# A 64-row score product of the sparse-attention heads contracts all 128 rows

**Profile.** One profiled execution on the slowest core, in us unless ns is written; L12 is line 12 of the kernel. 1 busy time (PEld: TensorE's weight loads), 2 busy tenths in 40 slices (PEclk: granted clock), 3 DMA queues, 4 the chain that ended last, 5 costly groups with the idle time before them and its releaser, 6 DMA issues.

```text
span 784.5 us, 10032 instructions
## 1 busy us (share of the span) xinstructions
PE 685.8 (87%) x3381; PEld 539.3 (69%) x3385; DVE 428.8 (55%) x865; ACT 361.6 (46%) x613; POOL 116.4 (15%) x126
## 2 busy tenths in 40 slices
PE   2999989999999999999999999999279999789800
PEld 2787767867778778787787888785158887666600
DVE  4523755613444545445454333632769998778736
ACT  5434454502333434334343222432649997778614
POOL 9500000000000000002220111422021111000052
PEclk9999999999899999999999999999769999999965
DMA  9832310045120310212103142529679999999662
GB/s 318 235 107 55 108 54 0 2 160 166 40 81 24 95 55 1 81 54 81 54 1 106 43 148 107 174 85 308 238 235 342 328 350 355 349 361 368 232 239 110
DMA packets 87475, 122.60 MB, mean 156 GB/s; under 512 B 8353, under 2 KB 70916, under 8 KB 87428
## 3 DMA queue, kind: packets, MB, share of 16 engines
q1 hardware_dynamic: 79972, 95.25, 36.9%
q0 software_dynamic: 4576, 16.26, 5.9%
q10 hardware_dynamic: 2880, 10.49, 3.3%
HBM read 105.73 MB, written 16.25 MB: 155 GB/s over the span
## 4 chain that ended last, share of the span: by engine, by line
PE 72%; DMA 12%; DVE 7%; issue 3%; ACT 3%; SPq 1%; POOL 0%; ACTq 0%; DVEq 0%; POOLq 0%
PE bank L1654 18%; PE bank L1656 17%; PE bank L1655 17%; PE bank L1777 5%; DMA raw_a<-in_w_exp_up 4%; PE bank L1765 3%; PE bank L1750 3%; DMA raw_c<-in_w_exp_up 3%; DMA raw<-in_w_exp_down 2%; PE bank L1850 2%; DMA raw_b<-in_w_exp_down 2%; PE bank L1745 1%; DVE x L1620 1%; PE bank L1786 1%; DVE m_lo L1422 1%
## 5 line engine op out<-in xcount | busy, mean ns | idle before, releaser
L1654 PE MATMUL bank<-hT_hi,w_hi 128*128 128x512 f32 (+1 forms) x384 | 153.9, 401 | 1.2 <-DVE w_lo L1305 1.2
L1656 PE MATMUL bank<-hT_hi,w_lo 128*128 128x512 f32 (+1 forms) x384 | 150.7, 392 | 0.0
L1655 PE MATMUL bank<-hT_lo,w_hi 128*128 128x512 f32 (+1 forms) x384 | 150.6, 392 | 0.0
L1305 DVE TENSOR_TENSOR w_lo<-raw,w_hi 128x1024 fp32r<-128x1024 f32 (+2 forms) x68 | 81.3, 1195 | 121.9 <-ACT w_hi L953 121.8
L953 ACT ACTIVATE w_hi<-raw 128x1024 fp32r<-128x1024 f32 (+2 forms) x68 | 67.3, 990 | 47.2 <-PE bank L1656 38.3
L1654 PEld LDWEIGHTS bank<-hT_hi,w_hi 128*128 128x128 f32 (+1 forms) x384 | 72.2, 188 | 16.8 <-DVE w_lo L1305 1.4
L1656 PEld LDWEIGHTS bank<-hT_hi,w_lo 128*128 128x128 f32 (+1 forms) x384 | 71.9, 187 | 16.6
L1655 PEld LDWEIGHTS bank<-hT_lo,w_hi 128*128 128x128 f32 (+1 forms) x384 | 72.1, 188 | 15.0
L977 ACT ACTIVATE prob<-prob,negmax 128x128 f32<-128x128 f32 (+1 forms) x80 | 44.9, 562 | 73.6 <-DVE negmax L1264 73.3
L1264 DVE CUSTOM_DVE_ANT_0 prob<-bank,master 128x128 f32<-128x128 f32 (+1 forms) x80 | 39.2, 490 | 67.6 <-PE bank L1745 28.8
L1654 PE MATMUL bank<-m_hi,xT_hi 128*128 128x512 f32 x128 | 54.4, 425 | 12.7 <-DVE xT_lo L1540 8.3
(11 more groups left out here) (312 smaller groups left out, 1314.4 us busy)
## 6 DMA issues: line engine op xcount, KB each, us to landing
raw<-in_w_in SPq DMA_DIRECT2D x22, 1024.0 KB, 6.3
y_dram<-y_sb ACTq DMA_DIRECT2D x16, 512.0 KB, 6.7
raw_c<-in_w_exp_down SPq DMA_DIRECT2D x10, 512.0 KB, 6.9
raw<-in_w_exp_gate SPq DMA_DIRECT2D x9, 512.0 KB, 5.3
raw<-in_w_exp_up SPq DMA_DIRECT2D x9, 512.0 KB, 7.2
raw<-in_cmp_w SPq DMA_DIRECT2D x4, 1024.0 KB, 5.3
raw<-in_w_out SPq DMA_DIRECT2D x4, 1024.0 KB, 5.0
raw_a<-in_w_exp_gate SPq DMA_DIRECT2D x8, 512.0 KB, 5.5
```

Of the source, the lines that this page charges most:

```text
L1305: dve.tensor_tensor(piece_split(w_lo, a), piece_raw(a), piece_split(w_hi, a).bitcast(F32), ALU.subtract).then_inc(lo_done, 1)
L1654: pe.matmul(out_, a_hi, b_hi, start=start, stop=False)
L1655: pe.matmul(out_, a_hi, b_lo, start=False, stop=False)
L1656: return pe.matmul(out_, a_lo, b_hi, start=False, stop=stop)
```

**Old kernel.**

- time, median of 3 (lowest to highest): 787.79 us (786.4 to 787.82)
- profiled execution, first to last instruction: 784.5 us
- TensorE matmuls busy: 685.8 us, 87%
- TensorE weight loads busy: 539.3 us, 69%
- VectorE, ScalarE busy: 428.8 us (55%), 361.6 us (46%)
- DMA moved: 122.60 MB, mean 156 GB/s
- chain that ended last: PE 72%, DMA 12%, DVE 7%, issue 3%, ACT 3%
- L1744, 32 matmuls: 219.5 to 334.3 us
- L1745, 32 matmuls: 219.7 to 334.7 us

**Computes.**

```python
logits_s = (jnp.einsum('bhqd,bqkd->bhqk', q_i, k_g).astype(jnp.float32) * scale
            - slopes[None, :, None, None] * dist_s[:, None])
...
logits = (jnp.einsum('bhnqd,bnkd->bhnqk', qb, k_band).astype(jnp.float32) * scale
          - slopes[:, None, None, None] * diff)
```

**Modification.** The second product contracts all 128 rows, with the same stationary operand as the first; it then adds q_lo k_lo as well, a product of the two low parts. The numbers of matmuls, of weight loads and of moving columns stay.

```diff
@@ -1740,10 +1740,9 @@
                 n = unit_width(u)
                 ps = take_sc(("QK", u))
                 if kind in "sw":
-                    branch, own = "sw".index(kind), slice(HD * (h % 2), HD * (h % 2) + HD)
-                    pe.matmul(ps[:, 0:n], nq2[:, h, P * i:P * i + P], nk_hi[:, branch, 0:n], start=True, stop=False)
-                    pe.matmul(ps[:, 0:n], nq2[own, h, P * i:P * i + P], nk_lo[own, branch, 0:n], start=False,
-                              stop=True).then_inc(sc_done, 1)
+                    branch, q = "sw".index(kind), nq2[:, h, P * i:P * i + P]
+                    pe.matmul(ps[:, 0:n], q, nk_hi[:, branch, 0:n], start=True, stop=False)
+                    pe.matmul(ps[:, 0:n], q, nk_lo[:, branch, 0:n], start=False, stop=True).then_inc(sc_done, 1)
                     return
```

**Outcome.** The edit saved 1.5% of the run time.

The changed kernel takes 774.0 us (median of 6, 771.34 to 776.67) beside 787.1 us for the kernel before (median of 6, 780.03 to 788.54). The ratio is 0.9852, with a 95% interval of 0.9821 to 0.9883: 11.6 us less, between 9.2 and 14.1. The gain is under 2% but clear of the noise. The two medians lie 13.1 us apart, a little more than the ratio says.

What follows compares the result with a forecast made beforehand. The prediction took TensorE to set the pace of the sparse heads, between 219 and 337 us. Savings of 5.8 and 4.8 us made 10.6 us, less about 1 us held back, for 778.2 us, range 775.8 to 782.5.

Steps and rivals of the forecast that it cites:

- the way in: Sparse heads, switch into the second score product: made full height, it adds less to the chain, saving 5.8 us in all.
- the way out: Sparse heads, transposes behind the second score product: 0.15 us less each of 32 times, saving 4.8 us.
- the reserve of 1 us: About 1 us held back from 10.6 us for new waits on ScalarE's exponentials or score banks, and for later stages.
- the later stages keep the gain: After the sparse heads, DMA-paced from 640 us: transfers should start earlier by nearly the whole gain; a new wait could keep a little.
- The strongest rival: Expert weights start no earlier, the DMA-paced stage swallows the gain, kernel stays at about 787.8 us; chance of the same 0.05.
- the step from the sum to the range: Whole kernel: 10.6 us of savings less about 1 us held back, giving 778.2 us, range 775.8 to 782.5.

**Why the prediction of 778.2 us was wrong in its range and right in its mechanism.**

**The main cause.** TensorE sets the pace of the sparse heads, and the kernel lost time there at every change between 128 and 64 contracted rows, because the next weight load did not run behind the matmul before it (at 512 columns it started 0.44 us after the load ahead of it, and 0.12 us once both products had 128 rows). With 32 score products raised from 64 to 128 rows, the stretch from the first sparse score to the first block-sparse one went from 116.72 to 107.25 us, and in second traces of both kernels from 116.72 to 107.26. That is 9.5 of the 11.6 us (9.2 to 14.1) that the timed runs show. In the chain of waits the second products add 5.4 us less and the transposes behind them 4.0 us less. With both products of a unit at 64 rows the stretch was 116.19 us, with the 64-row product put first in its bank 117.35 us, with half of the products raised 111.68 us, and with 128 rows but another stationary operand 107.26 us. So it is the change of height that costs, once on the way in and once on the way out; neither the number of rows by itself nor the shared operand matters.

**Right: the way in.** The prediction put what the second product adds, once it has 128 rows, at 0.11, 0.12, 0.17 and 0.23 us for its four widths, from 0.25, 0.31, 0.37 and 0.42. The changed kernel's chain of waits has these same four values, within 0.01 us. Summed over the stretch they saved 5.4 us of the 5.8 that were forecast.

**Nearly right: the way out.** It expected 0.15 us less in the transposes behind each of the 32 products. Measured were 0.26 to 0.11, 0.37 to 0.22, 0.48 to 0.36 (0.35 mostly) and 0.59 to 0.44 us for one to four transposes: 4.0 us in all, of the 4.8 that were forecast. Part of what both terms lack is lost at the start of the stretch, which comes next.

**Right: the reserve of 1 us.** The way in and the way out added up to 10.6 us, and the prediction held back 1 us of them for new waits, for ScalarE or for score banks among others. The stretch kept 9.5. About 0.8 us of what was lost is at the start of the stretch, where three scores follow each other closely: from the first score's start to the next projection tile it took 2.06 us before and 1.86 us after, where three units at the terms above should have saved about 1 us. The third score waits for VectorE to empty its bank, a wait for a score bank. On the weight loads' row it was 0.25 us before and is 0.73 us now:

```profile
220.71 0.19 PEld L1744 LDWEIGHTS bank<-nk_hi,nq 128*128 128x128 f32 x1 [0.25 <-DVE negmax L1264]
```

```profile
218.01 0.19 PEld L1744 LDWEIGHTS bank<-nk_hi,nq 128*128 128x128 f32 x1 [0.73 <-DVE negmax L1264]
```

**Right in the main: the later stages keep the gain.** The prediction expected the transfers of the expert weights to start earlier by nearly the whole gain. The first is issued at 525.5 us in both traces of the kernel before, and at 514.9 and 516.1 us in those of the changed one. From the first block-sparse score to the end the kernel before took 448.30 and 448.26 us in two traces, and the changed one 450.57 and 448.48. Two of them, first the kernel before and then the changed one, both with a granted clock of 0.93:

```profile
334.64:782.90 448.26, 373.33 (x1799) 294.97 (x1798) 267.36 (x442) 229.01 (x357) 79.41 (x75) 0.93 0.58 203
```

```profile
326.82:775.30 448.48, 372.70 (x1799) 294.54 (x1798) 267.73 (x442) 229.39 (x357) 79.49 (x75) 0.93 0.58 204
```

The strongest rival, that the last, DMA-heavy stage swallows the gain and the kernel stays at 787.8 us, did not happen. But single executions can lose part of it there. From the first block-sparse score to the end the trace with 128 rows and another stationary operand took 453.5 us and the one with half of the products raised 453.8; the two variants whose stretch was not shortened took 449.7 (both products at 64 rows) and 451.5 us (the 64-row product first). Why these differ is not settled.

**Wrong: the step from the sum to the range.** The measured 774.0 us lies 1.8 us under the low end of 775.8. The prediction took its 9.6 us from the single base of 787.79 us, left 2.4 us of room below, and names nothing in that room for the scatter of executions or for a gain beyond its terms. It needed room for both. The measured ratio of 0.9852, put on the same base, would give 776.1 us, inside the range; the rest is a median of 787.1 us for the kernel before in place of 787.79, and two medians that lie 13.1 us apart where the ratio says 11.6. Of those 11.6 us the terms explain 9.5. The scatter of executions is larger than the room was: 781.17 to 791.48 us for the kernel before in one comparison, 771.34 to 776.67 us for the changed one in another. Part of it is TensorE's clock. From 200 to 210 us, ahead of anything that the change touches, the granted clock is 0.66 in one trace of each kernel, 1.00 in the other trace of the changed one and 0.83 in the other of the kernel before, and the first sparse score starts anywhere from 216.78 to 219.58 us.

**Open.** Two comparisons gave 0.9852 (0.9821 to 0.9883) and 0.9839 (0.9795 to 0.9883), and the kernel with 128 rows and another operand 0.986 (0.982 to 0.9901). The 9.5 us of the stretch alone would be 1 - 9.5/787.1 = 0.988, inside all three intervals, yet all three lie below it. Taken together, the 33 timed executions of the kernel before average 786.7 us and the 12 of the changed one 774.7, 12.0 us apart; if the executions are independent, the 95% interval of this difference is about 1.5 us to either side (an estimate from their scatter), and 9.5 lies outside it. The two pairs of traces, 784.5 - 774.6 = 9.9 us and 782.9 - 775.3 = 7.6 us apart, cannot decide: both traces of the changed kernel are of the slowest of its six executions (776.67 of 771.34 to 776.67 us, and 777.22 of 771.82 to 777.22 us). So some 2 us more are likely real. Where they come from, perhaps half-clock spells that fall in other places when the stretch is shorter, is not shown.

**What to carry to other kernels.**

Read the cost of a matmul from what it adds to the chain of waits beside its full-height neighbours, not from its busy time: 64 idle rows were free, about 0.3 us for each pair of changes of height (9.5 us for 32 pairs) was not. Where a stream of 128-row products holds a lone one over fewer rows, fill its rows with something harmless (here the product of two low parts, which the split had left out), or put the short ones next to each other. A wait on a weight load that names "issue" or a long finished engine, right where the number of rows changes, is the sign to look for.

**What the runs showed of the hardware.**

- A weight load runs behind a streaming matmul when both cover all rows (the load starts 0.12 us after the one before it, at 512 columns) or both the same 64 rows (a second product of 0.11 to 0.24 us); on a change of height, at 512 columns, the next load came 0.42 to 0.44 us later, nearly the 0.47 us that the trace gives the product before it. In the run with both products at 64 rows, the second load starts 0.11 us after the first:

```profile
269.46 0.18 PEld L1744 LDWEIGHTS bank<-nk_hi,nq 64*128 64x128 f32 x1
269.57 0.19 PEld L1745 LDWEIGHTS bank<-nk_lo,nq 64*128 64x128 f32 x1
```

- The Trainium skill, page "TensorEngine Tiling (Array Packing)", section "Key Properties", says that a change of the tiling mode, as opposed to a change of tile within it, drains the engine. The traces agree as far as they show it: across a change of height the next load does not run behind the product before it, and one change cost 0.13 to 0.20 us.
- The same notes, the Trainium skill's page "TensorE: Matmul & The Clock Gate", section "Part 3: Packing small matmuls — row/col tiling", say that weight loads overlap running matmuls only when their row groups differ. (That section of the Trainium skill also has loads pulled ahead when they go to a background weight buffer, and that fits the traces.) On the first sentence these traces show otherwise: with all 128 rows on both sides, a load started at 263.95 us under a matmul that had started at 263.86 us, and 512-column products followed each other at 0.23 us. The measurement decides.
- Two products in a row with the same stationary operand were no faster than two with different ones: 107.25 and 107.26 us for the stretch.
- TensorE's clock fell to its lower level, 1.2 GHz (a granted clock of 0.50, from 202 to 206 us in the trace of the kernel before), though the profile has the engine busy 10.00 of 10.00 us from 190 to 200 us and again from 200 to 210. What it did when the clock fell were 32 products of only 32 columns each (L1898):

```profile
L1898 PE MATMUL bank<-kcp,nq x32: 276/276/402, 197.2 to 201.5; 128*128 128x32 f32 x32
```

In six of the eight traces the clock fell while these products ran; in the first trace of the changed kernel and in the one with another stationary operand, with the same products at about the same time, it stayed at 1.00 up to 208 us.
